# Gated output of the linear attention transposed by DMA instead of TensorE, and one running sum instead of two in its backward passes

## The diff under test

The second running sum is gone: a backward step makes only the `C_ex` sum, and ACT takes both exponentials from it. Its column t+1 is what `C_in` had in column t, so the queries read their plane one column on; a tile's row gets a 129th column for that, which POOL copies from column 64, whose value is the same. All POOL products now read `EX` by tiles with a pitch of 129 in place of one run of 512. The transposes `u` and the ACT copies are gone: SP issues for each tile one DMA transpose from `ub` straight into `UT`, in the iteration in which `ub` is written. Four semaphores `d_ut`, one a tile of a step, tell of the landing; DVE waits for them before it writes `ub` again, PE and the third residual load before the output projection. The key transposes stay on TensorE.

```diff
-    t1 = sb("t1", [128, 2, D], F32)
+    t1 = sb("t1", [128, 2, D + 8], F32)
-    EX = t1[:, :, :].rearrange("p a (b c) -> p a b c", b=2)
+    EX = t1[:, :, :].rearrange("p a (k t c) -> p a k t c", k=2, c=129)
...
-                u += [("c", i + 1, x, part) for part in range(2 if back(i + 1) else 1)]
+                u.append(("c", i + 1, x, 0))
...
-            if 0 in halves(i - 1):
-                u.append(("u", i - 1, 0, 0))
...
-                    ins = e.matmul(pb[:, i * 128:(i + 1) * 128], lhsT=X[:, x, i * 128:(i + 1) * 128], rhs=C_ex if j else C_in, start=True, stop=True)
+                    ins = e.matmul(pb[:, i * 128:(i + 1) * 128], lhsT=X[:, x, i * 128:(i + 1) * 128], rhs=C_ex if back(s) else C_in, start=True, stop=True)
...
-                pe.wait_ge(a_u, l, NS - 1)
+                for n in range(4):
+                    pe.wait_ge(d_ut[n], l, NS - 1)
...
             if back(s):
-                e.memset(EX[:, x, 0, 63:n:128], 1.0).then_inc(*g_fix(l, s, x, 0))
-                e.memset(EX[:, x, 1, 64:n:128], 1.0).then_inc(*g_fix(l, s, x, 1))
+                e.tensor_copy(out=EX[:, x, 0, 0:nt, 128], in_=EX[:, x, 0, 0:nt, 64]).then_inc(*g_fix(l, s, x, 2))
+                e.memset(EX[:, x, 1, 0:nt, 64], 1.0).then_inc(*g_fix(l, s, x, 0))
+                pool.wait_ge(g_fix, l, s, x, 2)
+                e.memset(EX[:, x, 0, 0:nt, 64], 1.0).then_inc(*g_fix(l, s, x, 1))
...
+                if 0 in halves(i - 1):
+                    u_transposed(l, i - 1)
                 for u in its[i]:
                     if u[0] == "col":
                         ada(u[1] + 2)
+
+        def u_transposed(l, s):
+
+            h = head(s, 0)
+            for n, t in enumerate(tiles_of(s)):
+                sp.wait_ge(v_ub, l, s, n // 2)
+                e.dma_start_transpose(out=UT[:, 2 * h:2 * h + 2, tk(t)], in_=ub[:, n, :]).then_inc(*d_ut[n](l, s, by=16))
```

More of the change, by code:

```diff
@@ L443, in build @@
     d_sw = [sig("d_sw%d" % i) for i in range(2)]
+    d_ut = [sig("d_ut%d" % i) for i in range(4)]
     d_pt = [[sig("d_pt%d%d" % (hp, i)) for i in range(3)] for hp in range(2)]
@@ L507, in gla_free @@
             elif kind == "c":
-                pe.wait_ge(a_ex, l, u[1], u[2], 1 if u[3] or not back(u[1]) else 0)
+                pe.wait_ge(a_ex, l, u[1], u[2], 1)
             elif kind == "o":
@@ L606, in gla_unit @@
                 ins.then_inc(*p_o(l, s, j))
[L607 to L614, removed]
         def gla(l):
@@ L869, in exps @@
             for k in range(2):
-                part = k if back(s) else 0
                 sign = (-1.0, 1.0)[k] if back(s) else (1.0, -1.0)[k]
-                act.wait_ge(p_cum, l, s, x, part)
-                e.activation(out=EX[:, x, k, 0:n], in_=ps[bank["c", s, x, part]][:, 0:n], func=AF.Exp, scale=sign).then_inc(*a_ex(l, s, x, k))
+                act.wait_ge(p_cum, l, s, x, 0)
+                e.activation(out=EX[:, x, k, 0:n // 128, 0:128], in_=ps[bank["c", s, x, 0]][:, 0:n].rearrange("p (t c) -> p t c", c=128),
+                             func=AF.Exp, scale=sign).then_inc(*a_ex(l, s, x, k))
         def cast_m(l, s, n, t):
@@ L1081, in gla @@
                     if s > NG:
-                        dve.wait_ge(p_ut, l, s - 1)
+                        for n in range(len(tiles_of(s - 1))):
+                            dve.wait_ge(d_ut[n], l, s - 1)
                     for j in range(len(pairs_of(s))):
@@ L1121, in decays @@
             dve.wait_ge(a_ex, l, s, x, 1)
-            upper = EX[:, x, 0, 63:n:128] if bw else EX[:, x, 1, 63:n:128]
-            lower = EX[:, x, 1, 64:n:128] if bw else EX[:, x, 0, 127:n:128]
+            upper = EX[:, x, 0, 0:nt, 0] if bw else EX[:, x, 1, 0:nt, 63]
+            lower = EX[:, x, 1, 0:nt, 64] if bw else EX[:, x, 0, 0:nt, 127]
             e.tensor_copy(out=TA[:, x, a:b], in_=upper).then_inc(*v_d(l, s, x, 0))
@@ L1410, in mults @@
                 pool.wait_ge(p_o, l, s - 2, len(pairs_of(s - 2)) - 1)
-            e.tensor_tensor(out=qm_of(s, x)[:, 0:n], in0=UT[:, 2 * h, span_of(s)], in1=EX[:, x, 0, 0:n], op=ALU.mult).then_inc(*g_qm(l, s, x))
+            by_tile = lambda a: a.rearrange("p (t c) -> p t c", c=128)
+            q0 = 1 if back(s) else 0
+            e.tensor_tensor(out=by_tile(qm_of(s, x)[:, 0:n]), in0=by_tile(UT[:, 2 * h, span_of(s)]), in1=EX[:, x, 0, 0:nt, q0:q0 + 128],
+                            op=ALU.mult).then_inc(*g_qm(l, s, x))
             last = [s_ for s_ in range(s) if x in halves(s_)]
@@ L1573, in load @@
                     if l % 2 == 0:
-                        sp.wait_ge(a_u, l, NS - 1)
+                        for n in range(4):
+                            sp.wait_ge(d_ut[n], l, NS - 1)
                     else:
```

23 lines of the change are left out of this document (9 added, 14 removed).

## The computation

```
b   = cumsum(log_a)                      # inside a chunk
qb  = b - log_a if strict else b         # strict: the backward direction
q_t = q * exp(qb);   k_t = k * exp(-b)
att = where(mask, q_t @ k_t.T, 0);       o_intra = att @ v
S   = exp(b_last) * S + k_end.T @ v;     o_inter = q_t @ S_prev
o   = o_forward + flip(o_backward)
y   = (o * rsqrt(mean(o*o) + eps) * norm_g * silu(g)) @ w_out
```

## Where the time went without the edit

| What | Value |
|---|---|
| Time, median of 3 runs (range) | 3209.89 us (3207.42 to 3217.22) |
| The profiled execution: its own time, its span | 3212.22 us, 3210.1 us |
| Spans of the 8 cores | 3195.3 to 3210.1 us |
| Busy over the span: PE, PEld, DVE, ACT, POOL | 73%, 53%, 54%, 47%, 33% |
| Layer 0's GLA part (first L538 to first L753) | 149.49 to 703.54 us |
| Layer 2's GLA part | 1739.01 to 2297.23 us |

### Its profile

The page is one execution under the profiler, slowest core; times in us unless marked ns, Lnnn a source line. Parts: engine busy times, 40 slices in busy tenths (PEclk is TensorE's granted clock), DMA queues, the critical chain, the costliest instruction groups (busy, mean ns, idle before and its releaser), DMA issues.

```text
span 3210.1 us, 62367 instructions; the slowest of 8 cores (3195.3 to 3210.1 us)
## 1 busy us (share of the span) xinstructions
PE 2336.8 (73%) x20272; PEld 1702.5 (53%) x20272; DVE 1726.0 (54%) x3835; ACT 1498.7 (47%) x3162; POOL 1075.4 (33%) x871
## 2 busy tenths in 40 slices
PE   2886888777587677677586779887775776677665
PEld 2765777654365555455343657766543654454442
DVE  0244445669355445555485444456693455555567
ACT  0234545654244434555443345466543455555543
POOL 1033545568400111110076335455683111111019
PEclk9987888989788878888587878788886788888878
DMA  8242423134476877786745424231345868887774
GB/s 184 87 96 63 88 71 78 26 76 166 89 131 124 133 132 129 120 122 113 137 143 117 116 53 86 67 73 21 97 160 86 138 114 123 121 126 120 125 139 170
DMA packets 725116, 350.01 MB, mean 109 GB/s; under 512 B 563840, under 2 KB 678848, under 8 KB 724800
## 3 DMA queue, kind: packets, MB, share of 16 engines
q1 hardware_dynamic: 599056, 299.60, 42.2%
q0 software_dynamic: 108672, 37.96, 11.2%
q10 hardware_dynamic: 17072, 8.48, 1.0%
HBM read 215.06 MB, written 36.70 MB: 78 GB/s over the span
## 4 chain that ended last, share of the span: by engine, by line
PE 39%; DVE 17%; issue 13%; POOL 9%; DMA 8%; ACT 6%; SPq 4%; ACTq 2%; DVEq 1%; POOLq 0%
PE psum L649 6%; PE psum L471 6%; PE psum L641 6%; PE psum L546 5%; DMA arena<-arena 3%; SPq L1545 3%; DVE t L1240 3%; POOL arena L1449 3%; PE psum L724 3%; PE psum L553 3%; DVE xt L1280 2%; PE psum L709 2%; PE psum L566 2%; DVE t L1245 2%; DMA arena<-natab 2%
## 5 line engine op out<-in xcount | busy, mean ns | idle before, releaser
L948 ACT ACTIVATE arena<-t,nm 128x832 bf16<-128x832 f32 (+1 forms) x544 | 512.7, 943 | 585.6 <-DVE nm L1249 298.8
L1240 DVE CUSTOM_DVE_ANT_0 t<-psum,arena 128x832 f32<-128x832 f32 x416 | 391.9, 976 | 127.0 <-PE psum L709 120.2
L709 PE MATMUL psum<-arena,UT 64*128 64x256 bf16 (+4 forms) x1536 | 156.2, 309 | 290.1 <-DVE nm L1249 228.4
L1435 POOL DMA_DIRECT2D arena<-na_w_in x64 | 57.1, 901 | 822.0 <-PE psum L649 822.0
L649 PE MATMUL psum<-arena,hT 128*128 128x128 bf16 x4480 | 314.8, 235 | 0.0
L724 PE MATMUL psum<-arena 128*128 128x64 bf16 (+1 forms) x3520 | 231.4, 203 | 114.1 <-DMA arena<-arena 113.2
L641 PE MATMUL psum<-hT,arena 128*128 128x512 bf16 (+1 forms) x1216 | 292.8, 392 | 26.2 <-DMA arena<-na_w_in 26.2
L553 PE MATMUL psum<-arena,hT 128*128 128x256 bf16 x2304 | 292.2, 287 | 16.3 <-DVE lnb L1094 16.1
L649 PEld LDWEIGHTS psum<-arena,hT 128*128 128x128 bf16 x4480 | 289.9, 107 | 16.4 <-issue 7.4
L753 PE MATMUL psum<-arena,UT 128*128 128x512 bf16 x1120 | 269.8, 401 | 38.5 <-DVE t L1277 22.4
L724 PEld LDWEIGHTS psum<-arena 128*128 128x128 bf16 (+1 forms) x3520 | 183.5, 103 | 196.8 <-issue 140.0
(11 more groups left out here) (130 smaller groups left out, 4179.5 us busy)
## 6 DMA issues: line engine op xcount, KB each, us to landing
adaW<-ada_w SPq DMA_DIRECT2D x80, 512.0 KB, 4.6
xs<-arena SPq DMA_DIRECT2D x54, 512.0 KB, 2.9
arena<-natab SPq DMA_DIRECT2D x32, 640.0 KB, 5.4
xt<-xs SPq DMA_DIRECT2D x35, 512.0 KB, 4.1
lnb<-rope SPq DMA_DIRECT2D x32, 512.0 KB, 5.4
xt<-xt SPq DMA_DIRECT2D x128, 128.0 KB, 2.3
arena<-na_w_in POOLq DMA_DIRECT2D x64, 256.0 KB, 6.8
arena<-xin SPq DMA_DIRECT2D x22, 512.0 KB, 6.5
```

What stands on the lines that cost most here:

```text
L709: ins = e.matmul(S[hp][:, c0:c0 + m], lhsT=UT[hs, p, tk(t)], rhs=KT[hs, p % 2, key:key + m], start=True, stop=True)
L948: e.activation(out=E[:, 2 * hp + (n + 1) % 2, 0:cols], in_=Sx[:, hp, 0:cols], func=AF.Exp, scale=-1.0, bias=nm[:, (n + 1) % T, hp:hp + 1], ...
L1240: e.tensor_tensor_reduce(out=Sx[:, hp, c0:c0 + m], in0=S[hp][:, c0:c0 + m], in1=tab[:, 2 * (p % 2) + hp, tc:tc + m], scale=1.0, scalar=3.0 ...
```

## Expected

The prediction took the chain of waits through PE, POOL and DVE as the bound, not PE's busy time alone. Its terms, -12 + 0 - 7 - 8 + 6 = -21 us, gave a median of 3189 us, range 3163 to 3213.

## Measured

The edit saved 1.6% of the run time.

The changed kernel took 3164.71 us (median of 9 runs) against 3214.59 us of the kernel before (10 runs), a ratio of 0.9841 with a 95% interval of 0.9821 to 0.9861: about 50 us, 1.6% faster. Forecast were 21 us. Runs and cores whose clock was held down for a whole run are left out of all comparisons.

| us | layer 0's GLA part | layer 2's GLA part | output projections, 1st, 3rd | layer 1 | layer 3 |
|---|---|---|---|---|---|
| before | 556.2 | 558.1 | 133.7, 132.9 | 763.1 | 672.6 |
| after | 535.7 | 533.1 | 134.1, 133.8 | 761.9 | 664.3 |

What follows compares the result with a forecast made beforehand.

Steps and rivals of the forecast that it cites:

- rival C: Whole kernel: every freed microsecond of PE counts, -37 us, 3173 us; chance 0.15.
- Running sum in block 2: Backward steps of block 2: half of the sums on the chain goes, less POOL's copy and wait; -12 us for two layers.
- the transposes on the chain: PE's transposes L613 on the chain in iterations 6 to 18: units behind come that much earlier, -7 us.
- POOL's price: POOL, each half in block 2: one copy at 0.10 us and a wait on itself of 0.20, so 0.3 us.
- Block 0: Running sum in block 0: 0.3 us gained before the exponentials is POOL's 0.3; 0 us, bounds -6 to +3.
- The last block: Last block: second sum and ACT's copies no longer stand ahead of exponentials or squares; -8 us, bounds -2 and -14.
- The end of each GLA part: Before the output projection: last DMA transposes are waited for in full, 3.0 us later a layer; +6 us (+4 to +8).
- The cover of the other transposes: SP's idle time hides the transposes' issue, 5.2 us a four-tile step; without it each step pays up to 5.2 us.
- Landings of over 5 us: Sign of being wrong: DMA transposes in the GLA layer, with other transfers under way, landing that late; 2.3 us was forecast.
- Rival B: Whole kernel: PE arrives earlier and waits for POOL or DVE instead; -2 us, 3208 us; chance 0.24.
- Rival D: POOL's products get slower with the pitch of 129; at twice the time 3238 us; chance 0.08.
- Rival E: All 40 steps: each output's landing is waited for as the last one is, +120 us, 3303 us; chance 0.03.

Runs made afterwards that it cites:

- DMA-alone run: The kernel before with PE's transposes of the gated output and ACT's copies replaced by DMA transposes, both running sums kept; 0.9921 of the kernel before.

## Afterwards

### Why the prediction was right and wrong

The direction was right. The range held (3164.7 in 3163 to 3213), but by 2 us at its lower edge, and that part of the range came from rival C, whose reason did not hold: this is luck. The size was wrong: 21 us were forecast, and it is 2.4 times that. By its steps:

- **Running sum in block 2, -12, and the transposes on the chain, -7.** This is the step that failed: both terms are too small, because the clock was put at nothing in them without a reason. In iterations 9 to 13 the two layers gained 2 x 20.6 = 41 us where these terms have 19. 19 of the 41 are removed work (15 the sum's and 4 the transposes', by the runs of each alone), 24 are clock, and 2 of idle time go against them. Alone, the sum gave 31 us in these iterations and the transposes 19. The terms took the chain's durations as they stood (3.57 us for 32 matmuls) and left the rest of PE's work at the speed that it had. So they left out that the clock falls at the wait of 4 us and that what stands behind ran at the lower level for up to 16 us (iteration 12 above). The earlier trace rows had the sign of it, a clock of 0.79 in a stretch in which PE was busy for 90%: the forecast read the busy share and not the clock. Iterations 4 to 8 and 14 to 17, where a part of the -7 was forecast, gave 7 us more.
- **POOL's price.** Right in sum: from the first small instruction to the product a half of iteration 11 takes 0.62 us, 0.35 before (440.04 to 440.39), so 0.27 more where 0.3 was taken. The copy alone took 0.19 where 0.10 was taken.
- **Block 0, 0.** Measured 1.3 us a layer less (81.7 to 80.4): 4.0 us of work went, 2.1 came back as idle time and 0.6 by the clock. Within the bounds given; the mechanism of the exponentials' pace was not tested by itself.
- **The last block, -8.** It came to nothing. With the last step on TensorE, so without the price of the end, iterations 18 to 25 take 96.8 us a layer, as before. 7.1 us of work went, 3.2 came back as idle time and 3.9 as half of the longer low time (23.9 us against 16.1). The low time is 20 to 25 us in every kernel with the sum made once and 16 to 18 in every kernel with it made twice, whichever way the transposes go; why is not shown.
- **The end of each GLA part, +6.** Right: 5.5 us measured from the last write to the projection, 2.5 before, 3.0 with TensorE in that one place. The loads behind the transposes stayed hidden: the output projections took 134.1 and 133.8 us against 133.7 and 132.9.
- **The cover of the other transposes.** It held, but for two places. Landings of over 5 us, which the prediction named as a sign of being wrong, did come, in step 21; on the slowest core DVE waited 3.4 us for them in layer 0 and 0.3 in layer 2. There POOL's waits for the swap loads rose as well, from 0.8 to 4.8 us in layer 0. The stretch of 119.65 us holds four iterations (10 to 13) and not five, so the next write of `ub` comes some 30 us later and not 24, which only helps.
- **Rival B** (freed time turns into waits) falls in block 2, where idle time went from 16.0 to 17.2 us, but is what happened elsewhere: 14.8 us of work a layer went there, and 2.3 were gained. **Rival C** (-37, 3173) was nearest to the time, but its reason, that each freed microsecond of PE counts once, holds neither there nor in block 2, where a microsecond of removed work went with two of time. **Rival D** had no ground: products at the pitch of 129 are not slower. **Rival E** falls: the landing is waited for at the end, and for 3.4 us where the weights' loads are in flight.

The Trainium skill's rule (VectorE: DVE Perf Modes, "Rules for kernel authors") prefers TensorE for a 128x128 transpose where PSUM will do as the destination, and the crossbar otherwise. Here the output projection reads the tile from `UT`, so that TensorE's way needs ACT's copy behind it, and the trace agrees with "otherwise" for these transposes as a whole: the DMA-alone run stands at 0.9921. For the last step, which has a reader close behind, TensorE and the copy are faster all the same: 3.0 us against 5.5.

**What stays open.** Layer 3's part is 8 us shorter after the change (672.6 to 664.3) and between 658 and 668 us in the other kernels, though none touches it; there is one profile of the kernel before. Of the 50 us, then, some 4 are not explained by the GLA layers. What brings the clock back sooner in one case than in another is open too, and it was not tried to keep it up in the last block.

### What to carry to other kernels

Where a stretch has PE at 80 to 90% and its granted clock at 0.8, split the time into idle, work, and busy time at the lower level before pricing an edit: behind a wait of 4 us PE ran at the lower level for up to 16 us here, which cost another 8. The order of the units behind it matters: moving the small transposes from that place gave 16 us without removing one, though not in every iteration. And look at each stretch by itself, as work removed outside block 2 gave next to nothing. A DMA transpose cost next to nothing here where its reader was an iteration away, 3 us at the last step, and landed up to 10 us later beside a burst of loads on another queue.

### What the runs showed of the hardware

- The same 32 conditioning matmuls took 6.93 us at a granted clock of 0.50 and 3.85 us at 0.94, behind waits of the same length (4.12 and 4.23 us).
- A DMA transpose of 128x256 landed after 2.3 us in the median, and after 7.6 to 12.5 us while eight loads of 256 KB were in flight; with these loads two at a time none took more than 5.6 us.
- With the units in the same order behind waits of 4.13 and 4.11 us, the clock was back for the conditioning in one iteration (4.14 us) and not in the next (6.83 us).
- POOL's products over views with a pitch of 129 elements took 1.12 to 1.14 us, those over a run of 512 took 1.17 to 1.18; a copy of 128x4 took 0.19 us, a memset of the same shape 0.10.
